# Set-up of a two-layer state-space and attention step rebuilt: C loaded in whole rows, x early, GpSimd's work regrouped, the tail's stores and loads reordered

## What was changed

C is loaded as whole rows of 4 KB into a new tile and laid out by VectorE and ScalarE; x and the decoding rows follow it at once, and what is needed later comes behind. GpSimd's casts leave the set-up, the roots of chunk 0 are taken four columns at a time, the copy of the scan's end goes to ScalarE, the sum of R0 from VectorE to GpSimd, and the start column of x in chunk 0 is set once. The tables of group 1 are finished ahead of the loop. The residual rows of unit 0 are loaded during group 6; the first two x tiles of chunk 1 are issued ahead of the decoding state's stores. In chunks 1 to 3 a row is squared and scaled before the next one is squared, and the load two rows on stands behind that.

```diff
-        for k, src in enumerate((m.c_re, m.c_im, m.c_re)):
-            e.dma_start(out=m.natC[:, :, k * 64:(k + 1) * 64], in_=src[0]).then_inc(*S["c_loaded"].dma("all"))
+        for k, src in enumerate((m.c_re, m.c_im)):
+            e.dma_start(out=m.rawC[:, k, :], in_=src[0].rearrange("g c n -> g (c n)")).then_inc(*S["c_loaded"].dma("all"))
...
# sp_setup: sRt (decoding x) and x0 now directly behind gB, mask2, swapf; Dv, Dg, Dgain behind x0
...
# pool_setup
-        for i in range(4):
-            w.wait_ge(*S["x0_loaded%d" % i].at(i))
-        for n in range(4):
-            self.pool_cast(e, w)
+    def pool_xr0(self, e, w, k):
+        r = slice(4 * k, 4 * k + 4)
+        w.wait_ge(*S["x_squared"].at(4 * k + 3))
+        e.tensor_scalar(out=m.rstdc[:, r], in0=m.ssqc[:, r], scalar1=EPS, scalar2=None, op0=ALU.add)...
+        e.tensor_tensor(out=m.rstdc[:, r], in0=m.rstdc[:, r], in1=m.mhalf[:, 0:4], op=ALU.pow)...
...
# act_setup, dve_setup
+        e.copy(out=m.natC[:, :, 64:128], in_=m.rawC[:, 1, :].rearrange("g (c n) -> g c n", c=16))...
+        for k in range(2):
+            e.tensor_copy(out=m.natC[:, :, k * 128:k * 128 + 64], in_=m.rawC[:, 0, :].rearrange("g (c n) -> g c n", c=16))...
...
# plan
-        P.extend([("xq", 0, r) for r in range(4)] + [("sbo",)] + [("xq", 0, r) for r in range(4, 8)] + [("td", 0), ("ml", 0, 0), ("w1", 0, 0), ("w2", 0, 0), ("w3", 0, 0)])
-        P.extend([("xn", 0, 0), ("xn", 0, 1), ("ml", 0, 1), ("xn", 0, 2), ("w1", 0, 1), ("xn", 0, 3), ("w2", 0, 1), ("w3", 0, 1), ("cast",), ("xn", 0, 4), ("xn", 0, 5), ("ta", 0), ("td", 1),
-                  ("xn", 0, 6), ("xn", 0, 7), ("tst", 0), ("ml", 1, 0), ("w1", 1, 0), ("w2", 1, 0), ("tsa", 0), ("w3", 1, 0), ("cast",)])
+        P.extend([("sns",)] + [("xq", 0, r) for r in range(4)] + [("snu",)] + [("xq", 0, r) for r in range(4, 8)] + [("ml", 0, 0), ("ml", 0, 1), ("xr0", 0), ("xr0", 1)])
+        P.extend([("w1", 0, 0), ("w2", 0, 0), ("td", 0), ("w3", 0, 0), ("xn", 0, 0), ("xn", 0, 1), ("w1", 0, 1), ("w2", 0, 1), ("ml", 1, 0), ("w3", 0, 1), ("cast",), ("cast",), ("xn", 0, 2), ("sbo",), ("xn", 0, 3)])
+        P.extend([("w1", 1, 0), ("w2", 1, 0), ("ml", 1, 1), ("ta", 0), ("w3", 1, 0), ("td", 1), ("cast",), ("cast",), ("dv",)] + [("xn", 0, r) for r in range(4, 8)] + [("tst", 0), ("tsa", 0), ("w1", 1, 1), ("w2", 1, 1), ("w3", 1, 1), ("tsa", 1), ("cast",), ("cast",)])
         P.extend([("sut",), ("sh0", 0), ("sh0", 1)])
...
             if g == 6:
-                P += [("vt",), ("gains",)] + [("wl", n) for n in range(self.WEIGHTS)]
+                P += [("xr", 0), ("sdu",), ("vt",)] + [("wl", n) for n in range(self.WEIGHTS)]
         P.extend(self.s5_tail(0) + [("tg", 7)])
-        P.append(("xr", 0))
-        sample = [("sho", 0), ("sho", 1), ("sge",), ("sgt",)]
-        P.extend(sample)
+        P.extend([("xld", 1, 0), ("xld", 1, 1), ("sho", 0), ("sho", 1)])
         for j in range(4):
-            spread(glu(0)[4 * j:4 * j + 4], self.s5_norm(1)[j * 3:(j + 1) * 3])
-            P.append(("sgl", j))
+            spread(glu(0)[4 * j:4 * j + 4], self.s5_norm(1)[max(j - 1, 0) * 4:j * 4])
+            P.extend(([("sge",), ("sgt",), ("shs",)] if j == 0 else [("gains",)] if j == 1 else []) + [("sgl", j)])
...
# s5_norm(c)
-        S = []
-        for r in range(9):
-            S += ([("xld", c, r), ("xq", c, r)] if r < 8 else []) + ([("xn", c, r - 1)] if r else [])
+        S = [("xld", c, 0), ("xld", c, 1)] if c > 1 else []
+        for r in range(8):
+            S += [("xq", c, r), ("xn", c, r)] + ([("xld", c, r + 2)] if r < 6 else [("",)])
...
# dve_ml / pool_ml
-        e.tensor_tensor(out=R0[:], in0=R0[:], in1=m.R02[:], op=ALU.add).then_inc(*S["r0_made"].up((g, h)))
+        w.wait_ge(*S["r0_made"].at((g, h)))
+        e.tensor_tensor(out=m.R0[h][:], in0=m.R0[h][:], in1=m.R02[:], op=ALU.add).then_inc(*S["r0_summed"].up((g, h)))
...
# pool_m -> act_m (the end of a scan), pool_xa
-        e.tensor_copy(out=m.Gend[:, :, gi:gi + 4].rearrange("p s g -> p g s"), in_=m.Gs[h][:, :, :, 65]).then_inc(*S["g_end"].up((g, h)))
+        e.copy(out=m.Gend[:, :, gi:gi + 4].rearrange("p s g -> p g s"), in_=m.Gs[h][:, :, :, 65]).then_inc(*S["g_end"].up((g, h)))
+        if g < 8:
+            return
         w.wait_ge(*S["x_weighed"].at((g, h, 0)))
...
# sp_sho -> sp_shs: the sixteen stores of the decoding state, now behind the first four steps of the GLU
```

More of the change, by code:

```diff
@@ L317, in lay_out @@
         self.u8, self.c1, self.c2, self.cmag = [sb(n, [128, NG, 8], F32) for n in ("u8", "c1", "c2", "cmag")]
+        self.top = both
+        self.rawC = sb("rawC", [64, 2, 1024], F32)
         self.top = xtg
@@ L438, in sp_setup @@
             e.dma_start(out=m.natB[:, k, :], in_=src[0].rearrange("g n c -> g (n c)")).then_inc(*S["b_loaded"].dma("all"))
-        e.dma_start(out=m.sRt[:], in_=m.xs.rearrange("s t d -> t s d")).then_inc(*S["sx_loaded"].dma("all"))
+        for k, src in enumerate((m.c_re, m.c_im)):
+            e.dma_start(out=m.rawC[:, k, :], in_=src[0].rearrange("g c n -> g (c n)")).then_inc(*S["c_loaded"].dma("all"))
         e.dma_start(out=m.gB[:], in_=m.norm_mix[0].partition_broadcast(128)).then_inc(*S["gain_loaded"].dma())
         for t, src in ((m.mask2, m.c_mask2), (m.swapf, m.c_swap)):
-            e.dma_start(out=t[:], in_=src).then_inc(*S["gain_loaded"].dma())
-        e.dma_start(out=m.Dv[:], in_=m.ssm_d[0].partition_broadcast(128)).then_inc(*S["gain_loaded"].dma("all"))
-        for k, src in enumerate((m.c_re, m.c_im, m.c_re)):
-            e.dma_start(out=m.natC[:, :, k * 64:(k + 1) * 64], in_=src[0]).then_inc(*S["c_loaded"].dma("all"))
-        for dst, src in ((m.Dg, m.ssm_d[0]), (m.Dgain, m.norm_mix[0])):
-            e.dma_start(out=dst[:], in_=ins_b(src.rearrange("(b f) -> b f", f=128), 1, 16)).then_inc(*S["sd_loaded"].dma("all"))
+            e.dma_start(out=t[:], in_=src).then_inc(*S["gain_loaded"].dma("all"))
+        e.dma_start(out=m.sRt[:], in_=m.xs.rearrange("s t d -> t s d")).then_inc(*S["sx_loaded"].dma("all"))
         for r in range(8):
@@ L450, in sp_setup @@
                 e.dma_start(out=m.x0[r][s * 64:(s + 1) * 64], in_=self.x_rows(0, s, r)).then_inc(*S["x0_loaded%d" % (r // 2)].dma(r // 2))
+        e.dma_start(out=m.Dv[:], in_=m.ssm_d[0].partition_broadcast(128)).then_inc(*S["skip_loaded"].dma("all"))
+        for dst, src in ((m.Dg, m.ssm_d[0]), (m.Dgain, m.norm_mix[0])):
+            e.dma_start(out=dst[:], in_=ins_b(src.rearrange("(b f) -> b f", f=128), 1, 16)).then_inc(*S["sd_loaded"].dma("all"))
         for k, src in enumerate((m.st_re, m.st_im)):
@@ L499, in pool_setup, with pool_sns @@
         e.memset(m.H0[:], 0.0).then_inc(*S["pool_set"].up("zero"))
+        for h in range(2):
+            e.memset(m.tA[h][:, :, :, 0:2], 0.0).then_inc(*S["pool_set"].up())
+    def pool_sns(self, e, w):
+        m, S = self.m, self.S
         w.wait_ge(*S["sn_done"].at("sq"))
@@ L503, in pool_setup @@
         e.tensor_tensor(out=m.ssqs[:], in0=m.ssqs[:], in1=m.srstd[:], op=ALU.pow).then_inc(*S["sn_root"].up("all"))
-        for i in range(4):
-            w.wait_ge(*S["x0_loaded%d" % i].at(i))
-        for n in range(4):
-            self.pool_cast(e, w)
+    def pool_xr0(self, e, w, k):
+        m, S = self.m, self.S
+        r = slice(4 * k, 4 * k + 4)
+        w.wait_ge(*S["x_squared"].at(4 * k + 3))
+        e.tensor_scalar(out=m.rstdc[:, r], in0=m.ssqc[:, r], scalar1=EPS, scalar2=None, op0=ALU.add).then_inc(*S["x_rstd"].up())
+        w.wait_ge(*S["x_rstd"].last())
+        sig = S["x_rstd"].up(4 * k + 3)
+        e.tensor_tensor(out=m.rstdc[:, r], in0=m.rstdc[:, r], in1=m.mhalf[:, 0:4], op=ALU.pow).then_inc(*sig)
+        for i in range(3):
+            S["x_rstd"].table[4 * k + i] = S["x_rstd"].count[0]
     def pe_setup(self, e, w):
@@ L519, in pe_setup @@
             if k == 4:
-                w.wait_ge(*S["c_loaded"].at("all"))
+                w.wait_ge(*S["dve_setup"].at("c_placed"))
+                w.wait_ge(*S["act_setup"].at("c_placed"))
             if k >= 6:
@@ L539, in act_setup @@
             e.copy(out=dst[:], in_=m.banks[h][:, 0:64]).then_inc(*S["a_copied"].up(h))
-        w.wait_ge(*S["sx_loaded"].at("all"))
-        e.activation(out=m.sHN[:], in_=m.sRt[:], func=AF.Square, scale=SCALE_D, accum_out=m.ssqs[:]).then_inc(*S["sn_done"].up("sq"))
         w.wait_ge(*S["pool_set"].at("small"))
@@ L547, in act_setup @@
         e.activation(out=m.rho[:], in_=m.XR[:], func=AF.Exp).then_inc(*S["act_setup"].up("rho"))
[L548 to L552, removed]
+        w.wait_ge(*S["c_loaded"].at("all"))
+        e.copy(out=m.natC[:, :, 64:128], in_=m.rawC[:, 1, :].rearrange("g (c n) -> g c n", c=16)).then_inc(*S["act_setup"].up("c_placed"))
         w.wait_ge(*S["dve_setup"].at("frac"))
@@ L564, in act_setup, with act_sns, act_snu @@
             e.copy(out=m.BC[k // 2][:, :, c0:c0 + 8].rearrange("p g c -> p c g"), in_=m.banks[(2 + k) % 8][:].rearrange("p (c g) -> p c g", c=8)).then_inc(*S["c_out"].up(k))
```

(105 more changed lines are left out.)

19 lines of the change are left out of this document (9 added, 10 removed).

## The program it belongs to

```python
def _trunk(x, h0_re, h0_im, ...):              # D_MODEL 1024, 64 groups x 16 channels, 64 complex states
    for layer in range(2):
        hn = rmsnorm(x, norm_mix[layer])
        if layer == 0:
            y, hr, hi = s5_mixer(hn, ...)
        else:
            q = rmsnorm(hn @ w_q, q_norm)       # 16 heads of 64
            y = gqa_sink_attention(q, k_all, v_all, window 128, ALiBi, sinks) @ w_o
        x = x + y
        x = x + sqrelu_mlp(rmsnorm(x, norm_ffn[layer]), w_up[layer], w_down[layer])   # D_FF 4096
        if layer == 0:
            k_all, v_all = shared_kv(x, kv_norm, w_kv, k_norm)

def s5_mixer(u, h0_re, h0_im, a_re, a_im, log_dt, b_re, b_im, c_re, c_im, d_skip, w_glu):
    ab_re, ab_im, bb_re, bb_im = s5_discretize(a_re, a_im, log_dt, b_re, b_im)   # exp, cos, sin, 1/a
    bu = einsum('blgc,gnc->blgn', u, bb)
    x[t] = ab * x[t - 1] + bu[t]                # complex, per group and state
    y = einsum('blgn,gcn->blgc', x_re, c_re) - einsum('blgn,gcn->blgc', x_im, c_im)
    z = gelu(y + d_skip * u) @ w_glu
    gate_in, gate = split(z, 2)
    return gate_in * sigmoid(gate), last state
```

## The kernel as it stood

| | |
|---|---|
| time, median of 2 runs | 3250.0 us (3249.16 to 3250.85) |
| profiled execution, its own time | 3254.8 us |
| span of its slowest core; of all cores | 3253.2 us; 3214.1 to 3253.2 us |
| mean granted TensorE clock of that core | 0.948 |
| busy: PE, DVE, ACT, POOL | 87%, 38%, 34%, 31% |
| chain that ended last: PE, DMA, DVE, issue, ACT, POOL | 73%, 11%, 4%, 4%, 4%, 2% |
| of it DMA xst<-xp; W<-wup; trb<-sTr | 3%; 3%; 2% |
| SyncE issues C (three loads) | 9.9 to 25.2 us, two of them 6.66 and 7.92 us long |
| SyncE issues x of chunk 0 | 27.3 to 37.7 us |
| VectorE has the last table coefficient (c2R) | 45.1 us |
| GpSimd's first table multiply of a group in the loop | 195.3, 217.5 and 240.5 us |
| GpSimd waits for scans; for x sums, 100 to 290 us | 51.8 us (16 times); 31.1 us (8 times) |
| VectorE busy, 120 to 240 us | 33.1, 31.0 and 32.6 of each 40 us |
| DMA busy share in the 40 us from 80, 120, 160 and 200 us | 1.10, 0.97, 1.00, 1.01 |
| ScalarE waits for xst over the run | 114.8 us (19 times) |

### Its profile

How to read it: one execution, slowest core, us unless ns; L and a number is a source line. 1 busy time by engine, 2 the same in 40 slices (tenths; PEclk the granted TensorE clock), 3 DMA queues, 4 the chain that set the end, 5 groups by cost and what they waited for, 6 DMA issues and landing times.

```text
span 3253.2 us, 48728 instructions; the slowest of 8 cores (3214.1 to 3253.2 us)
## 1 busy us (share of the span) xinstructions
PE 2844.1 (87%) x16771; PEld 1428.8 (44%) x16771; DVE 1225.2 (38%) x2184; ACT 1098.9 (34%) x2041; POOL 1007.4 (31%) x1144
## 2 busy tenths in 40 slices
PE   2576699888998799999998899999999999987899
PEld 2474245434444445444443344444444444433454
DVE  3775145424242434310134444444434344432301
ACT  3432332332323232413143452525252535323120
POOL 2343363635535262615130221304040404023040
PEclk9787799999999999999999999999999999988899
DMA  9999477869678696745552434445354545452243
GB/s 136 167 138 178 115 233 202 228 187 233 188 206 212 196 246 198 229 143 207 181 181 91 156 119 168 155 136 191 130 193 143 178 148 169 137 167 77 87 142 133
DMA packets 170603, 546.68 MB, mean 168 GB/s; under 512 B 25244, under 2 KB 93116, under 8 KB 127804
## 3 DMA queue, kind: packets, MB, share of 16 engines
q1 hardware_dynamic: 114476, 498.21, 47.6%
q0 software_dynamic: 51152, 45.09, 11.6%
q10 hardware_dynamic: 4736, 0.26, 0.2%
HBM read 539.26 MB, written 96.14 MB: 195 GB/s over the span
## 4 chain that ended last, share of the span: by engine, by line
PE 73%; DMA 11%; DVE 4%; issue 4%; ACT 4%; POOL 2%; SPq 2%; DVEq 0%; ACTq 0%; POOLq 0%
PE bank L1312 25%; PE bank L1302 23%; PE bank L1322 5%; PE bank L1333 5%; PE bank L1343 3%; DMA xst<-xp 3%; DMA W<-wup 3%; DMA trb<-sTr 2%; PE bank L1371 1%; PE bank L1293 1%; PE bank L1383 1%; PE bank L2237 1%; PE bank L1241 1%; ACT HN L1469 1%; PE bank L1203 1%
## 5 line engine op out<-in xcount | busy, mean ns | idle before, releaser
L1302 PE MATMUL bank<-XT,W 128*128 128x512 bf16 x4096 | 965.1, 390 | 43.0 <-ACT Hh L1540 20.7
L1312 PE MATMUL bank<-W,Hh 128*128 128x512 bf16 x4096 | 947.6, 384 | 0.5 <-DVE HNt L1740 0.5
L1925 POOL TENSOR_TENSOR Hh<-Hh 128x512 bf16<-128x512 bf16 x512 | 551.3, 1079 | 808.9 <-ACT Hh L1540 805.0
L1302 PEld LDWEIGHTS bank<-XT,W 128*128 128x128 bf16 x4096 | 394.1, 100 | 505.0 <-issue 103.6
L1312 PEld LDWEIGHTS bank<-W,Hh 128*128 128x128 bf16 x4096 | 390.4, 99 | 452.4 <-issue 38.6
L1540 ACT ACTIVATE Hh<-bank 128x512 bf16<-128x512 f32 x512 | 305.7, 597 | 730.2 <-PE bank L1302 728.6
L1795 DVE TENSOR_TENSOR scf<-bank,bias 128x512 f32<-128x512 f32 x248 | 160.4, 685 | 325.9 <-PE bank L1371 320.8
L1322 PE MATMUL bank<-W,XTg 128*128 128x512 bf16 x1024 | 232.5, 389 | 29.0 <-DVE HNt L1740 25.9
L1599 ACT ACTIVATE exb<-scf 128x512 bf16<-128x512 f32 x248 | 151.7, 626 | 262.9 <-DVE scf L1795 171.0
L1842 POOL TENSOR_SCALAR rstd<-ssq 128x4 f32<-128x4 f32 x24 | 5.5, 228 | 628.1 <-ACT HNt L1525 627.3
L1322 PEld LDWEIGHTS bank<-W,XTg 128*128 128x128 bf16 x1024 | 101.4, 100 | 157.1 <-issue 43.9
(11 more groups left out here) (366 smaller groups left out, 3041.2 us busy)
## 6 DMA issues: line engine op xcount, KB each, us to landing
W<-wup SPq DMA_DIRECT2D x128, 1024.0 KB, 6.8
W<-wdn SPq DMA_DIRECT2D x128, 1024.0 KB, 5.0
W<-wglu SPq DMA_DIRECT2D x32, 1024.0 KB, 7.6
W<-wkvq SPq DMA_DIRECT2D x27, 1024.0 KB, 5.3
wyb<-sWy SPq DMA_DIRECT2D x48, 384.0 KB, 9.4
wup<-w_up POOLq DMA_DIRECT2D x16, 1024.0 KB, 22.9
wdn<-w_down POOLq DMA_DIRECT2D x16, 1024.0 KB, 31.8
R<-xp SPq DMA_DIRECT2D x8, 2048.0 KB, 17.5
```

The costliest lines, as they stand in the source:

```text
L1302: ins = e.matmul(m.banks[b][:, 0:512], lhsT=W[:, kt, (ft % 4) * 128:(ft % 4 + 1) * 128], rhs=m.XT[:, kt, :], start=(kt == 0), stop=(kt == 7))
L1312: ins = e.matmul(m.banks[b][:, 0:512], lhsT=m.Hh[:, ft, r * 128:(r + 1) * 128], rhs=W[:, f, :], start=(ft == 0), stop=(ft == 31))
L1925: e.tensor_tensor(out=m.Hh[:, ft, :], in0=m.Hh[:, ft, :], in1=m.Hh[:, ft, :], op=ALU.mult).then_inc(*S["squared"].up((l, u, ft)))
```

## On the chip

The kernel now needs 1.8% less time.

The changed kernel takes 3190.88 us, the median of 11 runs, against 3250.0 us before: a ratio of 0.982, 95% interval 0.9799 to 0.9842, or 51 to 65 us less. On one more chip the ratio was 0.9788 (0.9757 to 0.9819). In some executions the cores of one die run at a lower granted clock and the time is longer; the ratios, spans and ranges of times given here leave those out. The profiled execution took 3174.9 us, less than any of the other nine, so its 80 us to the profiled one of before overstate the gain. Its mean span over the cores was 3158.5 us; over all ten executions it was 3167.2 us, and 3236.7 us in the trace of before.

A forecast was written before the change was run, and what follows sets the result against it. TensorE was taken to carry 73% of the chain, with gains only where it waits and transfers limiting them. Terms 22 + 14 + 16 + 60 = 112 us, less 10 given back: 3250 - 102 = 3148 us, range 3115 to 3182.

The forecast's parts named there:

- the sum for everything ahead of the first down projection: Gains of the first 480 us, before the first down projection: about 72 us expected from the engines' removed waits.
- The gain of chunks 2 and 3: x rows of chunks 2 and 3: loads flying during a row of work give 20 us back in each chunk.
- chunk 1: x rows of chunk 1: norming a row before the next is squared hides its load, 20 us back.
- Set-up: Start of the kernel, where TensorE idles until 69 us: first tables about 24 us earlier possible, 22 us counted.
- Loop: Eight-group loop: GpSimd's waits gone and one add off VectorE take 2 us off each of seven groups, 14 us.
- Tail: First GLU, 315 to 331 us: x rows issued behind sixteen state stores; putting the stores behind saves 16 us.
- The 10 us given back for transfers: DMA engines about fully taken from 80 to 240 us, so work drawn forward lands later: 10 us off the gain.
- Strongest way to the other side: Weight casts, started later and squeezed into a shorter loop, delay transfers; gains go and ScalarE stalls on scans: 3255 us.

## Looking back

### Why the direction was right and the size wrong

The forecast was 3148 us, 102 us less, with a range of 3115 to 3182 us. Measured were 3190.9 us, 59 us less by the medians, or 1.8% (1.6 to 2.0), where a gain of over 2% had been given a chance of 0.88. The step that failed is the sum for everything ahead of the first down projection: 72 us were expected there and 28 came, because the weight casts and other transfers in flight took back what the engines had gained, and only 10 us had been set aside for that. The gain of chunks 2 and 3, forecast at 40 us, came. Point by point, in 8-core means of the profiled executions:

- The largest part of the gain is the order of the x rows in chunks 2 and 3. Before, each row was loaded right before its own use, after the norm two rows back; now a load flies while the row between is squared and scaled. The forecast was 40 us for these two chunks; the two stretches lost 45 us in one trace and 40 in another. With this order alone in the kernel before they lost 37 us against its first trace, and the kernel took 3214.7 and 3212.4 us against 3237.1 and 3232.9 us on the same chip: 21 us that are shown by themselves, a good third of the whole. The rest comes with the other parts of the change, above all the set-up and the loop, of which 24 us were left at the first GLU matmul.
- For chunk 1 the same mechanism was forecast at 20 us and the stretch lost 9. The forecast's own rows left less: of ScalarE's 39.5 us of waits for x before 480 us, 22.5 were counted with the tail, so 17 remained. And its rows lie where the weight casts are still under way: single x rows held the chain for 14.2 and 6.5 us from the GLU on.
- Set-up: the first table was forecast 22 us earlier, and came 28.6 us earlier (67.6 to 39.0 us).
- Loop: this term was mis-sized. 2 us a group were forecast from taking GpSimd's waits and one add off VectorE, and the groups went from 22.9 to 22.3 us, 0.6 us each. GpSimd's waits were slack, and VectorE, the busiest engine there, got no time back: from 120 to 240 us it was busy 107.6 us instead of 96.7. The forecast saw what VectorE gives up, two adds of 0.69 us a group, not that GpSimd's operations read SBUF, the on-chip memory, beside more of VectorE's than before. Four scans a group took 1.17 us each instead of 0.71, and the product behind the scans took 2.38 us beside GpSimd's product with D instead of 0.69. With the add put back on VectorE the scans took 0.74 us, other VectorE operations stood beside GpSimd's and took up to 3.0 us, and the groups took 22.7 us. The Trainium skill, SBUF — State Buffer, section SBUF: two separate sides, calls the port pair of the two "an exclusive lock, not a bandwidth split". These traces agree that the two hold each other up, with 2.38 us for a pair of scans beside the add and 1.42 us without; they don't tell a lock from a division.
- Tail: 16 us were forecast from issuing the x rows ahead of the decoding state's sixteen stores. The 16.2 us wait behind the stores did go, and a 14.2 us wait for the fourth x row came in the same GLU (17.1 to 21.0 us on the other cores); with the rest, the GLU took 71.6 us to the up projection instead of 66.2. This is the term that failed outright, and the runs show on what: x rows landed there after 11.1 us (median of one core), and after 4.5 to 6.3 us with seven casts moved behind the loop or four left out; the GLU then took 57.9 and 60.2 us.
- The 10 us given back for transfers were the term sized worst. From the first GLU to the first down matmul 36 us were forecast, and 4 came. Of the set-up's and loop's, 24 us were left at the first GLU matmul. The set-up gained 28.6 us and the groups some 4, so 9 were lost behind them: GpSimd now waits up to 16 us to queue a cast, as the cast eight back lands after 87 to 114 us instead of 27 to 39. With seven casts moved behind the loop, 11 us of this came back at the GLU. Moving the reload of the decoding rows, the other new wait there, forward brought 1 us.
- Two runs show that the casts' transfers take part of the gain; neither shows that they take all of what is missing. With seven casts moved behind the loop the up projection began 24 us earlier and the down projection 5 us later than in the changed kernel, and the time, 3181.3 to 3196.3 us, was about the same as the changed kernel's on other chips. With four casts left out the down projection began 13 us earlier, and the mean span over the cores was 3151.7 us against 3168.2 in the changed kernel beside it. The casts' start is a part of it: the DMA engines were 0.68 taken from 40 to 80 us where they had been 1.06.
- Strongest way to the other side: named was the casts' crowding, with all gains returned. The mechanism was the right one: of the 72 us forecast for the time up to the first down matmul 28 came (479.0 to 451.3 us). Chunks 2 and 3 lie behind it and kept theirs, so it could not turn the sign.

What stays open is how the rest of the first 450 us divides between transfers and the chain through VectorE and the tables. Four casts less brought 13 us, where 20 to 35 had been expected; a weight tile that landed after 29 us was then in the chain, while the DMA engines were 0.47 taken from 300 to 360 us. How much of the GLU's time is due to `gains`, the small VectorE operations moved into it, was not tried. That the row order alone gave 21 us on one chip and 37 to 45 us between traces isn't explained either; on that chip the kernel before was 15 us faster, and the changed kernel wasn't run there. From unit 4 to the end two traces of the changed kernel differ by 12 us, so a few us there can't be told apart.

### What to carry to other kernels

A load issued right before its own use exposes its whole landing; look in the chain for a step that repeats with its transfer's time, and place the load one unit of work ahead. Where the DMA engines are nearly full, as here in the loop and the GLU behind it, most of a gain of the engines can be paid back at the next transfer: add up what the transfers of the stretch take before counting it, and don't let a reordering leave them idle at the start. An elementwise operation moved from VectorE to GpSimd was not free for VectorE here, as both then read SBUF at the same time: look at what will stand beside what, not only at which engine gives up work.

### What was not expected of the hardware

- VectorE's scans of 264 elements took 1.17 us each in the loop beside GpSimd's add, and 0.71 to 0.74 us without. A VectorE product of 512 elements took 2.38 us beside a GpSimd product of 2.54 us, and 0.69 us without.
- Of three loads of C, 256 KB each in rows of 64 values laid out at a distance, the second and third kept SyncE's issue for 6.66 and 7.92 us (the first for 0.60); two loads of the same data in whole rows were issued in 0.58 us each, and x behind them began at 10.4 instead of 27.3 us.
- A small reload (four times 32 KB) took up to 22.7 us to land when four cast pieces of 512 KB were queued during its issue, and 30.3 us, with 8.7 us of issue before it, when they had been queued before it. Issued ahead of all casts it took 3.2 to 4.3 us.
